# Issuing the paged key and value loads of a decoder step from SyncE's queue instead of GpSimd's

## The chip, the core and the metric

The kernel runs on 1 core of one Trainium2 chip. The metric is device time in microseconds for one launch. Five engines run side by side and meet only at semaphores: TensorE (PE; its weight loads are PEld), VectorE (DVE), ScalarE (ACT), GpSimd (POOL) and SyncE (SP), which computes nothing and issues transfers.

## The reference

One step of a one-layer decoder trunk for 256 prompt tokens and 8 sample tokens together, all in float32. What matters here, cut from the reference:

```python
z = x @ w_in                                   # 2048 x 13316, split among four mixers and the gates
o_a = fox_fn(fq, fk, fv, logf)                 # attention; the sample tokens read a paged cache
#   k_past = cache_k[page_table]  (8 sequences x 8 pages of 128 rows x 4 heads x 128)
#   v_past = cache_v[page_table]; lf_past = cache_logf[page_table]
o_b = s5_mixer(...); o_c = hgrn2_mixer(...); o_d = gmlp_mixer(...)
merged = sum(sigmoid(gate_k) * (o_k @ w_branch[k]) for k in range(4))
x = layer_norm(alpha * x + merged @ w_out)
x = layer_norm(alpha * x + (silu(gate_ff) * up_ff) @ w_ffn_down)   # gate_ff, up_ff = x @ w_ffn_up
```

## The kernel before

All activations lie on chip, features on the partitions, 264 tokens in a row. The weights stream through in chunks of 512 x 256 numbers (512 KB). The first stage, up to about 885 us, has 244 chunks, numbered from 1, in an order set by `_passes()` (w_in, w_branch and two of the S5 mixer's); w_out and the two feed-forward matrices follow in loops with a ring of their own.

A chunk n of the first stage goes through four engines. SP issues its DMA (line 450) into slot `n % 5` of a ring, after chunk n-5 is used. ACT copies it to a rounded high part (line 1017), DVE subtracts to get the low part (line 1373), and PE multiplies: 24 matrix products (lines 631 to 633), 8 times high x high, high x low, low x high. `load_chunk`, `high`, `low` and `chunk` are the functions. Each engine has one program in a fixed order; between chunks it does the mixers' own work, at chunk numbers written in tables (`H_AT`, `S5_AT`) and in calls of `until` and `weights`.

The sample tokens' attention reads 64 pages of the key cache and 64 of the value cache, 256 KB each, four to a unit: 16 units of keys and 16 of values. The tile `kv` has two halves, so unit u may be loaded when unit u-2 is used (semaphore `kv_used`). PE multiplies key unit u just after chunk `K_AT[u]` (line 701) and value unit u just after chunk `V_AT[u]` (line 714). K_AT is 78, 82, 86, 91, 95, 99, 104, 108, 114, 119, 123, 127, 132, 136, 140, 145. V_AT is 154, then 3 more for each unit (4 for the last), up to 200.

In the kernel before, POOL issues these 128 transfers through its software queue. It reads a page number from the tile `pt` into a register (line 565) and issues one DMA (line 567), page after page, each unit as soon as `kv_used` allows. Between value units 1 and 2 it clears the tiles `ptt`, `cum_q` and `cum_k` (lines 591 to 596).

SP, besides its chunks, loads the 64 pages of log-forget values, 2 KB each: two pages behind every chunk from 64 to 95 (`C_LOGF`), each with a page register of its own (line 459) and a small DMA (line 465).

Of the kernel before, what the change touches and what calls it, by code (L numbers as in the profile page):

```python
# [10 lines left out]
ds = bass.ds  # L11
# [95 lines left out]
K_AT = [78 + (13 * u) // 3 + 2 * (u // 8) for u in range(16)]  # L107
V_AT = [154 + (46 * u) // 15 for u in range(16)]
# [96 lines left out]
def trunk(nc, A, O):  # L205
# [3 lines left out]
    def sem(name):  # L209
        if name not in sems:  # L210
            sems[name] = ctx.enter_context(nc.semaphore(name))
        return sems[name]

    def made(name, count):

        return sem("made"), [p[:2] for p in PRODUCTS if p[0] not in LONG].index((name, count - 1)) + 1
# [10 lines left out]
    def told(name, count):  # L227

        for who, names in TOLD.items():
            total = 0  # L230
            for n, (other, by) in enumerate(names):
                if other == name:
                    total += by
                    if total >= count:
                        return sem(who + "_told"), n + 1
            assert not total, (name, count)
        return sem(name), count

    def used(n):
        return sem("used"), n - FIRST + 1  # L240
# [23 lines left out]
    def place(name, shape, dt, off):  # L264
        return nc.alloc_sbuf_tensor_at(name, shape, dt, offset=base + off)
# [12 lines left out]
    kv = place("kv", [P, 2, 4, MIX], F32, at_kv)  # L278
# [29 lines left out]
    def fix(name, shape, dt=F32):  # L308
        n = 4
        for s in shape[1:]:  # L310
            n *= s
        t = place(name, shape, dt, off[0])
        off[0] += (n + 31) // 32 * 32
        assert off[0] <= at_keep, (name, off[0], at_keep)
        return t
# [14 lines left out]
    pt = fix("pt", [1, DEC * N_PAGES], I32)  # L330
# [93 lines left out]
    @block.sync  # L424
    def _(sp):
        w_in = A["w_in"][0]

        def weights_of(n):

            p, kc = CHUNKS[n - FIRST]  # L430
            kind, a, b, _ = PASSES[p]
            k = slice(kc * 512, kc * 512 + 512)
            if kind == "ff":
                return rows(w_in[kc * 1024:kc * 1024 + 1024, FF:FF + P]), 8
            if kind == "mix":
                c = COL[a] + b * COLS
                return rows(w_in[k, c:c + COLS]), CK
            if kind == "gate":
                c = GT + a * D_MODEL + b * COLS
                return rows(w_in[k, c:c + COLS]), CK  # L440
            if kind == "glu":
                return rows(A["s5_w_glu"][0][:, b * COLS:(b + 1) * COLS]), CK
            return rows(A["w_branch"][0, a][:, b * COLS:(b + 1) * COLS]), CK

        def load_chunk(n):
            src, k = weights_of(n)
            if n >= FIRST + RING:
                sp.wait_ge(*used(n - RING))
            dst = w_in_ring[:, n % RING, 1, :].rearrange("p (k c) -> p k c", k=k)
            sp.dma_start(dst, src).then_inc(sem(f"raw{n % RING}"), 16)  # L450

        for q in range(8):
            c = slice(2 * q, 2 * q + 2)
            sp.dma_start(x_t[:, c, :], A["x"][:, c, :]).then_inc(sem(f"x_loaded{q}"), 16)
            if q % 2 == 1:
                load_chunk(FIRST + q // 2)

        def page_register(n):
            return sp.value_load(pt[0:1, n:n + 1], min_val=0, max_val=A["cache_k"].shape[0] - 1)  # L459

        def load_logf(n):

            b, page = n // 8, n % 8
            src = A["cache_logf"][ds(page_register(n), 1)].rearrange("o h s -> (o h) s")
            sp.dma_start(past[b:P:32, page * PAGE:(page + 1) * PAGE], src).then_inc(sem("logf"), 16)  # L465

        for n in range(FIRST + 4, END):
            load_chunk(n)
            if n == C_STATES:
                sp.dma_start(s_smp[:, :, :], A["state_hgrn"]).then_inc(sem("s_smp"), 16)  # L470
            if n == C_STATES_OUT:
                sp.wait_ge(*told("h_smp_done", 1))
                sp.wait_ge(*made("h_os", 1))
                sp.dma_start(O["hgrn_sample"], s_smp[:, :, :]).then_inc(sem("h_store"), 16)
                sp.wait_ge(sem("pt_loaded"), 16)
            if C_LOGF <= n < C_LOGF + 32:
                if n == C_LOGF:
                    sp.wait_ge(*told("past_zero", 1))
                load_logf(2 * (n - C_LOGF))
                load_logf(2 * (n - C_LOGF) + 1)  # L480

        def load_square(w, c0, count, tiles):

            with nc.sync.Fori(0, count) as i:
                for j in range(2 * tiles):
                    n = c0 + j
                    src = w[(j % tiles) * 512:(j % tiles + 1) * 512, ds(i * (2 * COLS) + (j // tiles) * COLS, COLS)]
                    load_again(n, rows(src), i * (2 * tiles) + (n - RING2 + 1))

        def load_again(n, src, freed=None):  # L490
            if freed is not None:
                sp.wait_ge(sem("lo2"), freed)
            sp.dma_start(raw[:, n % RING2, :].rearrange("p (k c) -> p k c", k=CK), src).then_inc(sem(f"raw2_{n % RING2}"), 16)

        w_out = A["w_out"][0]

        def out_source(i, j):
            return rows(w_out[(j % 4) * 512:(j % 4 + 1) * 512, i * 512 + (j // 4) * COLS:i * 512 + (j // 4 + 1) * COLS])

        for j in range(RING2):  # L500

            sp.wait_ge(*used(END - RING + j // 2))
            load_again(j, out_source(0, j))
        for j in range(RING2, 8):
            load_again(j, out_source(0, j), j - RING2 + 1)
        with nc.sync.Fori(1, 4) as i:
            for j in range(8):
                src = w_out[(j % 4) * 512:(j % 4 + 1) * 512, ds(i * 512 + (j // 4) * COLS, COLS)]
                load_again(j, rows(src), i * 8 + (j - RING2 + 1))
        w_up = A["w_ffn_up"][0]  # L510
        with nc.sync.Fori(0, UP_STEPS) as i:
            for j in range(8):
                n = C_UP + j
                src = w_up[(j % 4) * 512:(j % 4 + 1) * 512, ds(i * COLS + (j // 4) * D_FF, COLS)]
                load_again(n, rows(src), i * 8 + (n - RING2 + 1))

        w_down = A["w_ffn_down"][0]
        with nc.sync.Fori(0, 2) as i:
            for j in range(4 * DOWN_CHUNKS):
                n = C_DOWN + j  # L520
                ps, kc = j // DOWN_CHUNKS, j % DOWN_CHUNKS
                src = w_down[kc * 512:(kc + 1) * 512, ds(i * (4 * COLS) + ps * COLS, COLS)]
                load_again(n, rows(src), i * (4 * DOWN_CHUNKS) + (n - RING2 + 1))
        for t4 in range(4):
            sp.wait_ge(*told("y_ready", t4 + 1))
            c = slice(4 * t4, 4 * t4 + 4)
            sp.dma_start(O["y"][:, c, :], yp[:, c, :]).then_inc(sem("stored"), 16)
        sp.wait_ge(sem("stored"), 16 * 4)
        sp.wait_ge(sem("h_store"), 16)
# [3 lines left out]
    def _(pool):  # L533
# [24 lines left out]
        pool.wait_ge(*told("branch3", 1))  # L558
        steps.do(pool.memset(past[:, :], 0.0))
        steps.tell("past_zero")  # L560

        def page_load(cache, n, u, j):
            page = pool.value_load(pt[0:1, n:n + 1], min_val=0, max_val=A["cache_k"].shape[0] - 1)
            src = A[cache][ds(page, 1)].rearrange("o p c -> (o p) c")
            pool.dma_start(kv[:, u % 2, j, :], src).then_inc(sem(f"kv{u % 2}"), 16)

        def load_keys(u):
            half, b = u // 8, u % 8  # L570
            if u == 0:
                pool.wait_ge(sem("h_store"), 16)
            if u >= 2:
                pool.wait_ge(sem("kv_used"), u - 1)
            for j in range(4):
                page_load("cache_k", 8 * b + 4 * half + j, u, j)

        def load_values(u):
            b, half = u // 2, u % 2
            pool.wait_ge(sem("kv_used"), 16 + u - 1)  # L580
            for j in range(4):
                page_load("cache_v", 8 * b + 4 * half + j, u, j)

        pool.wait_ge(sem("pt_loaded"), 16)
        for u in range(16):
            load_keys(u)
        for u in range(2):
            load_values(u)
        pool.wait_ge(*made("h_last", 1))
        pool.wait_ge(*told("h_last", 1))  # L590
        steps.do(pool.memset(ptt[:, :], 0.0))
# [3 lines left out]
        steps.do(pool.memset(cum_q[32:32 + HEADS, :], 1.0))  # L595
        steps.do(pool.tensor_copy(cum_k[0:HEADS, :, :], ident[0:HEADS, 0:HEADS].unsqueeze(2).to_broadcast([HEADS, HEADS, SEQ])))
        steps.tell("cum_zero")
        for u in range(2, 16):
            load_values(u)


    @block.tensor
# [1575 lines left out]
```

## Time and profile before

| | before |
|---|---|
| runs, median (lowest to highest) | 1822.05 us (1821.4 to 1823.84), 3 runs |
| the profiled execution | 1822.05 us, its span 1820.4 us |
| PE busy in the span | 1743.0 us (96%) |
| DVE, ACT, POOL busy | 1028.9 (57%), 780.4 (43%), 80.2 us (4%) |
| SP's queue on the chain that ended last | 3% of the span |
| transfers | 329.60 MB, mean 181 GB/s; POOL's software queue 33.56 MB of them |

The profile shows one execution. Busy time of PE counts matrix products whose ends are modelled and overlap, so short gaps between them don't show. SP does nothing that counts as busy; its work is seen in its timeline, in the lines of its instructions, and in the waits of its queue. "SPq" and "POOLq" are the instruction queues of these engines.

### The profile page before, as it was taken

How to read it: one execution, taken by the hardware profiler on the slowest of the kernel's cores; microseconds unless marked ns; L12 is line 12 of the kernel's file. 1: busy time of each engine (PE TensorE's matmuls, PEld its weight loads, DVE VectorE, ACT ScalarE, POOL GpSimd, SP SyncE). 2: the span in 40 equal slices, each digit the busy share in tenths (PEclk: the TensorE clock that was granted, in tenths of full speed). 3: DMA queues.
4: the chain of work that ended last, by engine and by line, in shares of the span. 5: the costliest groups of instructions: out<-in, count | busy, mean ns of one | idle time of the engine just before them, and what ended most of it. 6: DMA issues, size and time to landing. Idle time of an engine off the chain costs nothing.

```text
span 1820.4 us, 34267 instructions
## 1 busy us (share of the span) xinstructions
PE 1743.0 (96%) x13874; PEld 1678.1 (92%) x13874; DVE 1028.9 (57%) x1214; ACT 780.4 (43%) x844; POOL 80.2 (4%) x153
## 2 busy tenths in 40 slices
PE   6999999998999999999998899999999999999995
PEld 6999898887999988999997899999999999999994
DVE  7877687656747444455555644444444444454544
ACT  4554444374555444344333534344444443333331
POOL 1000000110111211000000000000000000000000
PEclk9999999999999999999998999999999999999997
DMA  6565565675676877666653355555555555555551
GB/s 220 150 195 140 150 213 169 221 223 151 212 212 184 281 243 229 186 176 183 197 180 120 117 183 174 183 174 182 175 182 175 181 177 181 178 185 163 177 171 48
DMA packets 301293, 329.60 MB, mean 181 GB/s; under 512 B 12415, under 2 KB 290435, under 8 KB 300932
## 3 DMA queue, kind: packets, MB, share of 16 engines
q1 hardware_dynamic: 288672, 291.80, 51.7%
q0 software_dynamic: 10240, 33.56, 5.8%
q10 hardware_dynamic: 2276, 2.76, 0.5%
q8 instruction: 75, 1.23, 0.3%
q14 instruction: 30, 0.25, 0.0%
HBM read 322.31 MB, written 5.77 MB: 180 GB/s over the span
## 4 chain that ended last, share of the span: by engine, by line
PE 87%; DVE 4%; SPq 3%; ACT 2%; DMA 2%; issue 1%; DVEq 0%; ACTq 0%
PE ps L952 16%; PE ps L951 16%; PE ps L953 16%; PE ps L631 12%; PE ps L632 11%; PE ps L633 11%; DMA w_in_ring<-in_w_in 1%; SPq L459 1%; PE ps L979 1%; SPq L465 1%; PE ps L849 1%; PE ps L714 1%; DVE w_split L1373 1%; PE ps L701 1%; ACT xh L1326 0%
## 5 line engine op out<-in xcount | busy, mean ns | idle before, releaser
L1961 DVE TENSOR_TENSOR w_lo<-w_raw,w_hi 128x1024 fp32r<-128x1024 f32 x296 | 362.1, 1225 | 415.0 <-ACT w_hi L1287 406.7
L1287 ACT ACTIVATE w_hi<-w_raw 128x1024 fp32r<-128x1024 f32 x296 | 313.8, 1061 | 521.6 <-PE ps L953 518.3
L631 PE MATMUL ps<-xh,w_split 128*128 128x264 f32 x1680 | 489.7, 292 | 29.1 <-DVE w_split L1373 20.3
L632 PE MATMUL ps<-xl,w_split 128*128 128x264 f32 x1680 | 481.4, 287 | 0.0
L633 PE MATMUL ps<-xh,w_split 128*128 128x264 f32 x1680 | 480.6, 286 | 0.0
L1373 DVE TENSOR_TENSOR w_split<-w_in_ring,w_split 128x1024 fp32r<-128x1024 f32 x244 | 298.1, 1224 | 222.1 <-ACT w_split L1017 212.2
L951 PE MATMUL ps<-xh,w_hi 128*128 128x264 f32 x1408 | 402.1, 286 | 10.1 <-DVE xl L2040 10.1
L952 PE MATMUL ps<-xl,w_hi 128*128 128x264 f32 x1408 | 402.7, 286 | 0.0
L953 PE MATMUL ps<-xh,w_lo 128*128 128x264 f32 x1408 | 401.9, 285 | 0.0
L1017 ACT ACTIVATE w_split<-w_in_ring 128x1024 fp32r<-128x1024 f32 x244 | 256.8, 1058 | 330.0 <-DMA w_in_ring<-in_w_in 276.1
L631 PEld LDWEIGHTS ps<-xh,w_split 128*128 128x128 f32 x1680 | 320.6, 191 | 59.0 <-issue 32.7
L632 PEld LDWEIGHTS ps<-xl,w_split 128*128 128x128 f32 x1680 | 320.5, 191 | 0.0
L633 PEld LDWEIGHTS ps<-xh,w_split 128*128 128x128 f32 x1680 | 319.7, 190 | 0.0
L951 PEld LDWEIGHTS ps<-xh,w_hi 128*128 128x128 f32 x1408 | 267.0, 190 | 11.0 <-issue 11.0
L953 PEld LDWEIGHTS ps<-xh,w_lo 128*128 128x128 f32 x1408 | 266.2, 189 | 0.0
L952 PEld LDWEIGHTS ps<-xl,w_hi 128*128 128x128 f32 x1408 | 266.0, 189 | 0.0
L951 PE MATMUL ps<-hh,w_hi 128*128 128x264 f32 x704 | 200.0, 284 | 2.3 <-issue 2.3
L952 PE MATMUL ps<-hl,w_hi 128*128 128x264 f32 x704 | 201.0, 285 | 0.0
L953 PE MATMUL ps<-hh,w_lo 128*128 128x264 f32 x704 | 200.4, 285 | 0.0
L951 PEld LDWEIGHTS ps<-hh,w_hi 128*128 128x128 f32 x704 | 133.1, 189 | 2.5 <-issue 2.5
L953 PEld LDWEIGHTS ps<-hh,w_lo 128*128 128x128 f32 x704 | 133.2, 189 | 0.0
L952 PEld LDWEIGHTS ps<-hl,w_hi 128*128 128x128 f32 x704 | 132.9, 189 | 0.0
(390 smaller groups left out, 1682.0 us busy)
## 6 DMA issues: line engine op xcount, KB each, us to landing
w_in_ring<-in_w_in SPq DMA_DIRECT2D x210, 512.0 KB, 3.7
w_raw<-in_w_ffn_up SPq DMA_DIRECT2D x176, 512.0 KB, 3.5
w_raw<-in_w_ffn_down SPq DMA_DIRECT2D x88, 512.0 KB, 3.5
w_in_ring<-in_w_branch SPq DMA_DIRECT2D x32, 512.0 KB, 3.5
kv<-in_cache_k POOLq DMA_DIRECT2D x64, 256.0 KB, 3.7
kv<-in_cache_v POOLq DMA_DIRECT2D x64, 256.0 KB, 3.9
w_raw<-in_w_out SPq DMA_DIRECT2D x32, 512.0 KB, 4.5
x_t<-in_x SPq DMA_DIRECT2D x8, 264.0 KB, 9.2
```

What stands on the lines that cost most here:

```text
L459: return sp.value_load(pt[0:1, n:n + 1], min_val=0, max_val=A["cache_k"].shape[0] - 1)
L465: sp.dma_start(past[b:P:32, page * PAGE:(page + 1) * PAGE], src).then_inc(sem("logf"), 16)
L631: nc.tensor.matmul(out, w_split[:, slot, 0, c], right_h[:, k, :], start=first, stop=False)
L632: nc.tensor.matmul(out, w_split[:, slot, 0, c], right_l[:, k, :], start=False, stop=False)
L633: ins = nc.tensor.matmul(out, w_split[:, slot, 1, c], right_h[:, k, :], start=False, stop=last)
L951: nc.tensor.matmul(out, w_hi[:, slot, c], rh, start=(first and kk == 0), stop=False)
L952: nc.tensor.matmul(out, w_hi[:, slot, c], rl, start=False, stop=False)
L953: ins = nc.tensor.matmul(out, w_lo[:, slot, c], rh, start=False, stop=(last and kk == CK - 1))
L1017: A_(w_split[:, n % RING, 0, :], w_in_ring[:, n % RING, 1, :], ACT.Copy).then_inc(sem("hi_done"), 1)
L1287: A_(w_hi[:, n % RING2, :], raw[:, n % RING2, :], ACT.Copy).then_inc(sem("hi2"), 1)
L1373: V.tensor_tensor(w_split[:, slot, 1, :], w_in_ring[:, slot, 1, :], w_split[:, slot, 0, :], ALU.subtract).then_inc(sem("lo_done"), 1)
L1961: V.tensor_tensor(w_lo[:, n % RING2, :], raw[:, n % RING2, :], w_hi[:, n % RING2, :], ALU.subtract).then_inc(sem("lo2"), 1)
```

## The change

The page loads move from POOL's program to SP's. POOL's program loses `page_load`, `load_keys` and `load_values` with their calls; its memsets stay. SP's gets the same 32 units, each put behind the issue of a fixed chunk, three before the one after which PE uses the unit. In a unit, the four page registers are now read first, then comes the wait, then the four DMAs. The waits have the same semaphores and values.

```diff
+        def load_keys(u):
+            half, b = u // 8, u % 8
+            pages = [page_register(8 * b + 4 * half + j) for j in range(4)]
+            if u == 0:
+                sp.wait_ge(sem("h_store"), 16)
+            if u >= 2:
+                sp.wait_ge(sem("kv_used"), u - 1)
+            for j, page in enumerate(pages):
+                src = A["cache_k"][ds(page, 1)].rearrange("o d c -> (o d) c")
+                sp.dma_start(kv[:, u % 2, j, :], src).then_inc(sem(f"kv{u % 2}"), 16)
+
+        def load_values(u):
+            b, half = u // 2, u % 2
+            pages = [page_register(8 * b + 4 * half + j) for j in range(4)]
+            sp.wait_ge(sem("kv_used"), 16 + u - 1)
...
             if C_LOGF <= n < C_LOGF + 32:
...
                 load_logf(2 * (n - C_LOGF) + 1)
+            for u in range(16):
+                if n == K_AT[u] - 3:
+                    load_keys(u)
+                if n == V_AT[u] - 3:
+                    load_values(u)
...
-        pool.wait_ge(sem("pt_loaded"), 16)
-        for u in range(16):
-            load_keys(u)
-        for u in range(2):
-            load_values(u)
         pool.wait_ge(*made("h_last", 1))
         pool.wait_ge(*told("h_last", 1))
         steps.do(pool.memset(ptt[:, :], 0.0))
...
-        for u in range(2, 16):
-            load_values(u)
```

Two places on SP's queue show it. The first lies among chunks 64 to 95. L450 issues a chunk, L459 reads a page register (a load and two register instructions), L465 issues a log-forget page. Before, one chunk's turn is:

```order
L450 DMA w_in_ring<-in_w_in 128x4x256 [waits used]
L459 TENSOR_LOAD pt
L459 ISA x2
L465 ISA
L465 DMA past<-in_cache_logf 4x128
L459 TENSOR_LOAD pt
L459 ISA x2
L465 ISA
L465 DMA past<-in_cache_logf 4x128
L450 DMA w_in_ring<-in_w_in 128x4x256 [waits used]
```

After the change, behind chunks 75, 79, 83, 88 and 92, four more register reads and four DMAs of a key page (L470) stand ahead of the next chunk; this is the last read of a unit and what follows it:

```order
L459 TENSOR_LOAD pt
L459 ISA x2
L470 ISA [waits kv_used]
L470 DMA kv<-in_cache_k 128x512
L470 ISA
L470 DMA kv<-in_cache_k 128x512
L470 ISA
L470 DMA kv<-in_cache_k 128x512
L470 ISA
L470 DMA kv<-in_cache_k 128x512
L450 DMA w_in_ring<-in_w_in 128x4x256 [waits used]
```

So the next chunk's issue now stands behind 8 loads and DMAs, and behind a wait for a unit that PE has to use first. The second place is the value stage. Before, SP's queue held chunks alone there:

```order
L450 DMA w_in_ring<-in_w_in 128x4x256 [waits used] x4
L450 DMA w_in_ring<-in_w_branch 128x4x256 [waits used]
L450 DMA w_in_ring<-in_w_in 128x4x256 [waits used] x4
L450 DMA w_in_ring<-in_w_branch 128x4x256 [waits used]
L450 DMA w_in_ring<-in_w_in 128x4x256 [waits used] x4
```

Now a unit of value pages (L478) stands behind every third chunk:

```order
L459 TENSOR_LOAD pt
L459 ISA x2
L478 ISA [waits kv_used]
L478 DMA kv<-in_cache_v 128x512
L478 ISA
L478 DMA kv<-in_cache_v 128x512
L478 ISA
L478 DMA kv<-in_cache_v 128x512
L478 ISA
L478 DMA kv<-in_cache_v 128x512
L450 DMA w_in_ring<-in_w_in 128x4x256 [waits used] x3
```

Three chunks follow each wait for `kv_used` there. POOL's queue keeps only its memsets and masks; PE's, DVE's and ACT's instructions keep their order.

## Rows read from the trace of the kernel before

**Rows 1.** The page: busy time of each engine.
```profile
PE 1743.0 (96%) x13874; PEld 1678.1 (92%) x13874; DVE 1028.9 (57%) x1214; ACT 780.4 (43%) x844; POOL 80.2 (4%) x153
```

**Rows 2.** Waits of SP's queue: total us, times, longest. Whole span, then 275 to 355 us.
```profile
SPq L450 <- PE ps L633: 652.3, 210, 11.8
...
SPq L450 <- PE ps L633: 0.9, 3, 0.4
```

**Rows 3.** Chain of waits between 300 and 356 us: shares by line.
```profile
by line: SPq L459 33.6%; SPq L465 28.2%; issue 12.6%; DMA w_in_ring<-in_w_branch 10.8%; SPq L450 9.7%; PE ps L631 4.0%; PE ps L632 3.7%; PE ps L633 3.7%; PE ps L690 1.9%; PE ps L701 1.7%
```

**Rows 4.** Timeline of SP: start us, duration us, engine, line, operation, count.
```profile
273.50 0.40 SPq L450 DMA_DIRECT2D w_in_ring<-in_w_in  x1
274.85 2.41 SPq L465 DMA_DIRECT2D past<-in_cache_logf  x2
277.32 0.40 SPq L450 DMA_DIRECT2D w_in_ring<-in_w_in  x1
...
350.68 0.40 SPq L450 DMA_DIRECT2D w_in_ring<-in_w_in  x1
...
352.04 2.43 SPq L465 DMA_DIRECT2D past<-in_cache_logf  x2
354.52 0.94 SPq L450 DMA_DIRECT2D w_in_ring<-in_w_in  x2
```

**Rows 5.** Instructions by line: SP's page register, log-forget and chunk DMAs; POOL's page register (ns).
```profile
L459 SPq TENSOR_LOAD <-pt x64: 452/720/1333, 227.9 to 352.7; - x64
...
L465 SPq DMA_DIRECT2D past<-in_cache_logf x64: 577/584/707, 229.3 to 353.9; - x64
...
L450 SPq DMA_DIRECT2D w_in_ring<-in_w_in x210: 367/368/1632, 1.9 to 867.2; - x105
...
L565 POOLq TENSOR_LOAD <-pt x128: 283/290/1178, 260.6 to 735.6; - x128
```

**Rows 6.** Timelines of ACT, DVE and PE: chunk 97's high part, low part, first product.
```profile
360.19 1.06 ACT L1017 ACTIVATE w_split<-w_in_ring 128x1024 fp32r<-128x1024 f32 x1 [0.43 <-DMA w_in_ring<-in_w_in]
...
362.21 2.35 DVE L1373 TENSOR_TENSOR w_split<-w_in_ring,w_split 128x1024 fp32r<-128x1024 f32 x2
...
368.32 0.29 PE L631 MATMUL ps<-xh,w_split 128*128 128x264 f32 x1
```

**Rows 7.** Timeline of ACT between the high parts of chunks 98 and 99.
```profile
362.64 1.28 ACT L1167 ACT_TABLE_LOAD   x1
...
372.65 2.01 ACT L1017 ACTIVATE w_split<-w_in_ring 128x1024 fp32r<-128x1024 f32 x2
```

**Rows 8.** Timeline of PE: first product of chunks 74 and 75.
```profile
280.25 0.59 PE L631 MATMUL ps<-xh,w_split 128*128 128x264 f32 x1 [4.06 <-ACT gate L1037]
...
285.69 0.42 PE L631 MATMUL ps<-xh,w_split 128*128 128x264 f32 x1
```

**Rows 9.** Transfers by line, last number us to landing; then windows (last columns: clock, DMA share, GB/s).
```profile
w_in_ring<-in_w_in SPq DMA_DIRECT2D x210, 512.0 KB, 3.7
...
kv<-in_cache_k POOLq DMA_DIRECT2D x64, 256.0 KB, 3.7
...
250.00:270.00 20.00, 20.00 (x162) 17.12 (x161) 15.44 (x25) 8.99 (x11) 3.91 (x7) 1.00 0.80 285
...
275.00:355.00 80.00, 74.58 (x564) 65.94 (x562) 56.40 (x83) 30.18 (x32) 8.59 (x16) 0.96 0.62 191
...
400.00:450.00 50.00, 42.11 (x325) 38.95 (x325) 32.38 (x33) 25.62 (x28) 5.37 (x10) 0.93 0.54 164
```

**Rows 10.** Chain of waits in the value stage: two value units on PE.
```profile
588.23 1.00 PE ps L714 x8
598.23 1.00 PE ps L714 x8
```

**Rows 11.** Value stage, 560 to 760 us: PE's waits; landing of SP's chunks (L450).
```profile
PE ps L631 <- DVE w_split L1373: 0.2, 1, 0.2
...
DMA to landing us min/median/max: 3.3/3.9/6.4
```

More of the change, by code:

```diff
@@ L459, in page_register @@
             return sp.value_load(pt[0:1, n:n + 1], min_val=0, max_val=A["cache_k"].shape[0] - 1)
+        def load_keys(u):
[12 more added lines that the diff above has]
+            sp.wait_ge(sem("kv_used"), 16 + u - 1)
+            for j, page in enumerate(pages):
+                src = A["cache_v"][ds(page, 1)].rearrange("o s c -> (o s) c")
+                sp.dma_start(kv[:, u % 2, j, :], src).then_inc(sem(f"kv{u % 2}"), 16)
         def load_logf(n):
@@ L560, in _ @@
         steps.tell("past_zero")
[L564 to L582, printed above, removed]
-        pool.wait_ge(sem("pt_loaded"), 16)
-        for u in range(16):
-            load_keys(u)
-        for u in range(2):
-            load_values(u)
         pool.wait_ge(*made("h_last", 1))
```

## The prediction

> **What bounds the kernel now.** First the page: PE is busy 96% of the span and POOL 4% [rows 1], so work taken from POOL gives nothing by itself; the question is what the same work does on SP. Second, the waits of SP's queue. Over the whole span SP waits 652.3 us, 210 times, for PE to free a ring slot, which is what a queue with time to spare looks like. Between 275 and 355 us it waits 0.9 us in 80 [rows 2]. Third, the chain of waits in that stretch: SP's page registers (L459, 33.6%), its log-forget DMAs (28.2%) and its chunk DMAs (9.7%) are 71.5% of it, PE's lines some 15% [rows 3]. While the log-forget pages are loaded, behind chunks 64 to 95, SP has no free time, and the chunks leave at its pace.
>
> Fourth, SP's timeline gives the pace. Chunk 75 is issued at 273.50 and chunk 76 at 277.32: 3.82 us for a chunk and its two pages. The pair of DMAs that starts at 352.04 is the last, so the x2 row at 354.52 holds chunks 96 and 97, and 350.68 is chunk 95. From 273.50 to 354.52 are 21 turns; 21 x 3.82 = 80.2, and the rest, 0.8, is the 0.9 of waiting [rows 2, 4].
>
> PE still isn't stopped by this in the kernel before. Chunk 97, the second of the x2 row, is issued at about 354.96, its high part starts at 360.19, its low part is done at 362.21 + 1.22 = 363.43, and PE comes to it at 368.32 [rows 4, 6]. The slack is 4.9 us. It is all the cover that this stretch has at its end.
>
> **What one page costs SP.** The trace has no key page on SP; the nearest rows are the log-forget page and the chunk. From the end of a chunk's issue (273.90) to the start of the first log-forget DMA (274.85) are 0.95 us: the register read and the address. The pair lasts 2.41 = 0.58 + 1.25 + 0.58, so a register read that follows such a DMA takes 1.25. The DMA itself takes SP 0.37 as a chunk and 0.58 as a log-forget page, and 0.06 lies behind it [rows 4, 5]. The bounds are 0.95 + 0.37 + 0.06 = 1.38 and 1.25 + 0.58 + 0.06 = 1.89 a page. I take 0.95, since in a unit the reads follow one another and only the first comes behind a DMA, and 0.47, the middle of the two DMAs (a key page has a computed address like the one, 128 rows like the other). That is 1.48 a page and 5.9 us a unit; bounds 5.5 and 7.6, of which I hold 6.8 (the plain mean of a log-forget page, 3.42 / 2 = 1.71) for the realistic top.
>
> The page "DMA: Bandwidth & Descriptors" of the Trainium skill (Latency and other measured facts) gives a register load about 600 ns as a floor. POOL's row has 290 ns, below it, and SP's shortest 452 ns [rows 5], so the measurement decides. With 0.6 in place of 0.45 the unit would be 6.5 us, and this sum 3.6 us higher.
>
> **The log-forget stretch.** Units 0 to 4 stand behind chunks 75, 79, 83, 88 and 92, where SP never rests, and unit 5 behind chunk 96, directly ahead of chunk 97. Nothing hides them: 6 x 5.9 = 35.4 us by the issue of chunk 97. Their waits cost nothing more: unit u-2 is used well before (K_AT[u-2] is at most chunk n-5), and the store of the states, which unit 0 waits for, is on its way since chunk 70. Chunk 97's data also has 1 MB of key pages ahead of it in the same queue. At 285 GB/s for a DMA share of 0.80 [rows 9], some 350 GB/s in full, 1 MB takes 3.0 us, of which the four issues cover about 2: 1.0 us more. PE's delay at chunk 97 is 35.4 + 1.0 - 4.9 = **31.5 us** (bounds: 6 x 5.5 - 4.9 = 28, and 6 x 6.8 + 1 - 4.9 = 37).
>
> Two small terms follow from it. After every unit the next chunk comes 3.82 + 5.9 = 9.7 us behind the last, while PE works 3 to 4 us on a chunk, so PE idles some 6 us. Before chunk 74 it idled 4.06 us, and then took 5.4 us for it instead of 3.0 [rows 8] (3.0 is a third of the 9.0 us between two value units, [rows 10]); the granted clock of the stretch is 0.96 [rows 9], so for some 3 us of the 80 it was at the lower of its two levels, 1.2 GHz. The next unit's idle time swallows each such loss but the last: **+2** (0 to 4). And ACT has a block of work from 362.64 to 372.65 between the high parts of chunks 98 and 99 [rows 7], which the slack covers today. With the slack gone, chunk 98 starts on PE at about 403 and chunk 99 can't start before its low part, some 10 + 2.3 us behind the high part of 98: **+1.5** (0 to 5).
>
> **The key stage behind it.** From chunk 97 on SP has time again and refills the ring, five chunks deep. Units 6 to 15 stand behind every fourth or fifth chunk. A unit delays the next chunk by 5.9 + 0.4 less the 3.0 in which SP would have waited anyway, about 3.3, and its landing by 1 more: 4.3, within a cover like the 4.9 of chunk 97. I take **+1** (0 to 8; the top if DVE, which works off the attention of the HGRN2 mixer in the same order, is held up each time).
>
> **The value stage.** Here the wait counts. Unit u-2 is used behind chunk V_AT[u] - 6, and the chunk that follows the load of unit u in SP's queue is V_AT[u] - 2. PE gets from the end of the one to the start of the other in 10.0 us: three chunks and a unit, from 588.23 + 1.0 to 598.23 + 1.0 [rows 10]. In that time now fit: 0.2 for SP to wake, 4 x 0.62 = 2.5 for the DMAs (the registers are read during the wait), 3.9 to landing [rows 11], 1.0 for the pages ahead, 1.06 + 1.22 on ACT and DVE and 0.2 between them: 10.1. So the cover is used up exactly. An excess e over 10.0 costs e / 2 a unit, as each chain spans two units, and there are 14 units. Where ACT or DVE are at other work, e is up to 1.5. I take e = 0.6: **+4** (0 to 10). Today PE waits 0.2 us for low parts there [rows 11].
>
> **What it removes.** POOL's 128 loads end on nothing that PE waits for, so they give 0. PE's idle time that isn't due to chunks, as the 50 - 42.1 = 7.9 us between 400 and 450 us [rows 9], hangs on ACT and DVE, which run in order behind the same late chunks; I let **-2** of it be swallowed (0 to -11).
>
> **The sum.** 31.5 + 2 + 1.5 + 1 + 4 - 2 = +38 us. Everything behind chunk 244 is unchanged. The profiled execution took 1822.05 us, which is also the median: 1860.
>
> **The rivals.**
> 1. The units are cheap and much is swallowed. A page at 1.38, no lost clock, and half of PE's other idle time taken as cover: 28 - 8 = +20, 1842. For it speaks that PE and SP run at nearly the same pace in the stretch; against it that PE's waits there go to ACT and DVE, which are late too.
> 2. The waits for `kv_used` become the bound. If the latency in the value stage is 13 instead of 10 us (three chunks queued behind each wait, 2.6 MB every 10 us), it costs 14 x 1.5 = 21, and with the key stage's 8 and a lump of 6.8 the sum is 37 + 2 + 1.5 + 8 + 21 = +70, 1892. Against it: the registers are read under the wait, and the chunks stand ahead of the next pages.
> 3. SP takes the pages into time that it has. The delay would have to stay within 4.9 us for six units, 0.2 us a page: no change, 1822. No row of SP is so short.
> 4. Faster. The software queue's transfers disturb the chunks' (landing 3.9 in the value stage, 3.3 at best [rows 11]); in one queue they land sooner, and with a page below 0.2 us on SP the idle 7.9 us between 400 and 450 [rows 9] go: 1814. It decides on the cost of a page alone: from 0.2 us upward the stretch at 275 to 355 loses more than this gives.
>
> The same page of the Trainium skill (Issuing engine by pattern) sends simple loads to Sync and calls its hardware queue generally faster, which by itself points to rival 4. Half of it is in this trace: a 256 KB page by POOL lands in 3.7 us, as long as a 512 KB chunk by SP [rows 9]. But nobody waits for that landing.
>
> **How the numbers follow.** The forecast has 0.67, rival 1 0.11, rival 2 0.15, rival 3 0.03 and rival 4 0.04. A measurement here tells about 0.2%, 3.6 us, from no change. Slower is the forecast with rivals 1 and 2, 0.93; the same 0.03; faster 0.04. The forecast's own range by its bounds is +26 to +54. Reaching half of rival 1 and a little toward rival 2, the range is 1842 to 1884.
>
> **What would show it.** In the profile after: SP waits next to nothing for PE from chunk 75 to 97; chunk 97 is issued near 390 instead of 355; a key unit takes SP 5.5 to 6.8 us from chunk issue to chunk issue beyond the pair of log-forget pages; PE waits for low parts (L1373) by some 30 us in that stretch, where it waited for none; the granted clock there falls below the 0.96 of before [rows 9]. In the value stage SP waits for PE's value products ahead of the L478 DMAs, some 3 us a unit, and PE's units lie 10.0 to 10.7 us apart. Behind 885 us both traces run alike, shifted. The prediction is wrong if a page costs SP below 1.2 or above 1.9 us, if the units in the value stage lie 11 us or more apart, or if PE's delay at chunk 97 isn't kept to the end.

## The result and the profile after

The changed kernel takes 1871.43 us (median of 4 runs, 1866.33 to 1877.89), the kernel before 1821.72 us (4 runs). The ratio is 1.0277, with a 95% interval of 1.0256 to 1.03: slower by 50 us. The profiled execution has a span of 1870.1 us, against 1820.4.

The page of the changed kernel, first the busy time of each engine, then the chain that ended last:

```profile
PE 1755.5 (94%) x13874; PEld 1688.5 (90%) x13874; DVE 1027.7 (55%) x1214; ACT 778.7 (42%) x844; POOL 11.5 (1%) x25
...
PE 80%; SPq 5%; DVE 5%; DMA 3%; ACT 3%; issue 2%; DVEq 0%; ACTq 0%
```

No engine has more to compute than in [rows 1], and POOL has nearly nothing. PE's 12.5 us more are for the same 13874 products: its mean granted clock was 0.974 in this execution, 0.983 in that of the kernel before. What grew is the part of the chain that lies on SP's queue (3% before), DMA, DVE and ACT.

The timeline of SP in the changed kernel (start us, duration us, engine, line, operation, count), around key unit 0 and then around unit 5, which stands ahead of chunk 97:

```profile
274.39 0.41 SPq L450 DMA_DIRECT2D w_in_ring<-in_w_in  x1
275.75 2.41 SPq L484 DMA_DIRECT2D past<-in_cache_logf  x2
281.06 1.94 SPq L470 DMA_DIRECT2D kv<-in_cache_k  x4
283.04 0.43 SPq L450 DMA_DIRECT2D w_in_ring<-in_w_in  x1
...
379.85 0.40 SPq L450 DMA_DIRECT2D w_in_ring<-in_w_in  x1
382.86 1.93 SPq L470 DMA_DIRECT2D kv<-in_cache_k  x4
384.83 0.43 SPq L450 DMA_DIRECT2D w_in_ring<-in_w_in  x1
```

The pair of log-forget pages ends at 278.16. Four register reads take until 281.06, 2.90 us, the four DMAs until 283.00, and the next chunk leaves at 283.04. A unit takes SP 4.9 us, not the 5.9 of the forecast. Unit 5, with no log-forget page between it and chunk 96, takes 4.6 (380.25 to 384.83). Chunk 97 leaves at 384.83 and not at 354.96 as in [rows 4]: 29.9 us later. Of these, 0.9 are there at chunk 75 already (274.39 against 273.50); the six units add 29.0, or 4.8 each.

The instructions of two lines of the changed kernel (ns: shortest, median, longest; first and last start):

```profile
L459 SPq TENSOR_LOAD <-pt x192: 260/272/1362, 228.8 to 781.1; - x192
...
L470 SPq DMA_DIRECT2D kv<-in_cache_k x64: 332/344/368, 281.1 to 567.0; - x64
```

Both are shorter than the rows that the forecast went by [rows 5]: the register load has a median of 272 ns, 720 before, and the DMA of a key page takes 344 ns, less than a chunk's 368.

The waits of SP's queue in the whole span, then from 275 to 385 us, then those of PE between 228 and 400 us, then PE's from 600 us to the end of the stage, and last the window of 275 to 355 us (last columns: clock, DMA share, GB/s):

```profile
SPq L450 <- PE ps L627: 474.6, 166, 11.8
SPq L478 <- PE ps L708: 79.0, 14, 11.5
...
SPq L450 <- PE ps L627: 0.5, 2, 0.3
...
PE ps L625 <- ACT gate L1031: 18.1, 4, 6.4
PE ps L625 <- DVE w_split L1367: 8.1, 3, 5.5
...
PE ps L625 <- ACT gate L1031: 6.4, 2, 4.3
PE ps L922 <- DVEq L225: 4.2, 2, 4.0
PE ps L625 <- DVE w_split L1367: 1.6, 3, 0.7
...
275.00:355.00 80.00, 62.49 (x435) 55.11 (x434) 41.76 (x61) 24.12 (x26) 0.00 (x0) 0.87 0.53 159
```

SP has less slack than in [rows 2] (652.3 us before) and a wait that is new: 79.0 us ahead of 14 value units, 5.6 each. In the log-forget stretch it still waits next to nothing, 0.5 us in 110, and no wait for `kv_used` stands ahead of a key unit (L470). And PE waits in the name of ACT's gate more than in that of a chunk's low part, in both stretches, which the forecast had not foreseen.

The two traces laid side by side, chunk by chunk, show where the time goes. This is the start of PE's first product of a chunk, less that in the kernel before, found by counting 24 products a chunk in the trace; the kernels below are those of the experiments:

```
chunk                        97    100    157    194    244   median us
changed kernel             +24.8  +32.3  +33.9  +50.9  +50.9  1871.43
keys on SP                 +24.4  +32.5  +34.8  +34.8  +34.8  1857.31
values on SP                +0.8   +0.1   -0.4  +15.7  +15.7  1837.76
values 1 chunk ahead       +23.6  +31.6  +33.6  +34.8  +34.8  1856.28
values 2 chunks ahead      +22.9  +30.5  +33.5  +36.5  +36.5  1856.72
one register a key unit    +15.4  +21.5  +21.5  +43.6  +43.6  1862.04
log-forget on POOL         -12.8  -12.5  -11.3   +4.4   +4.4  1827.68
  and values 1 ahead       -12.0   -9.8   -5.5   -3.7   -3.7  1815.21
all pages on POOL          -13.0  -12.9  -13.3  -13.3  -13.3  1810.75
early gates, changed       +25.9  +34.3  +36.5  +51.8  +51.8  1869.69
early gates, before         +1.3   -0.1   -0.5   +0.3   +0.3  1822.61
```

In the changed kernel the loss has two places: up to chunk 100, while the log-forget pages are loaded and just behind, and from 157 to 194, the value stage. Between them the traces run nearly alike, and behind them alike, shifted.

### The profile page after: what moved, and what is told of

It is laid out like the page before. It is cut to its first block, busy times and chain, and to the rows that moved or that the text cites. A ratio compares the mean times of both kernels' runs of the same rounds, so it can differ in the third digit from the quotient of the medians.

```text
span 1870.1 us, 34264 instructions
## 1 busy us (share of the span) xinstructions
PE 1755.5 (94%) x13874; PEld 1688.5 (90%) x13874; DVE 1027.7 (55%) x1214; ACT 778.7 (42%) x844; POOL 11.5 (1%) x25
## 4 chain that ended last, share of the span: by engine, by line
PE 80%; SPq 5%; DVE 5%; DMA 3%; ACT 3%; issue 2%; DVEq 0%; ACTq 0%
PE ps L946 15%; PE ps L945 15%; PE ps L947 15%; PE ps L625 10%; PE ps L626 9%; PE ps L627 9%; DMA w_in_ring<-in_w_in 3%; SPq L459 2%; SPq L484 1%; DVE w_split L1367 1%; PE ps L973 1%; PE ps L843 1%; ACT w_split L1011 1%; PE ps L708 1%; DMA w_in_ring<-in_w_branch 1%
```

## The experiments

### Each half of the change alone

Two kernels split the change. In one the keys go to SP and the values stay on POOL (`keys_on_sp`), in the other the reverse (`values_on_sp`). The value pages get two semaphores of their own, `vv0` and `vv1`, since here two kinds of queue would otherwise count up the same one. Keys alone, against the changed kernel:

```diff
-                if n == V_AT[u] - 3:
-                    load_values(u)
...
+            pool.dma_start(kv[:, u % 2, j, :], src).then_inc(sem(f"vv{u % 2}"), 16)
```

> Only the 16 key units move to SP; the 16 value units stay on POOL, with two semaphores of their own. Theory A (two separate costs: SP's time in the log-forget stretch for the keys, the wait for kv_used in the value stage): about +34 us over before, 1856, chunk 158's delay as in the changed kernel (+34) and nothing added behind it. Rival B (the two are one cost, a queue that is late once stays late and the value stage only inherits it): nearly all of the +50 stays here, or much less than 34.

Measured: 1857.31 us, ratio 1.0198 (1.0177 to 1.0219), 37 us over the 1820.22 of before in those runs; in the trace +34.8 at chunk 157 and exactly that behind it.

> Only the 16 value units move to SP, three chunks ahead of their use; the key units stay on POOL. Theory A: about +17 us over before, 1839, all of it between chunks 157 and 194, in a few steps where PE waits for ACT's gate. Rival B (the value stage suffers only because the ring is already late from the key stage): under +5.

Measured: 1837.76 us, ratio 1.0094 (1.0072 to 1.0117), 17.5 us over. The trace has -0.4 at chunk 157 and +15.7 at 194. The halves add up: 37 + 17.5 = 54.5 against 50 by the medians, 34.8 + 15.7 = 50.5 against 50.9 by the traces. Each has its own stretch. Rival B falls: the value stage loses as much with a ring that is not late as with one that is.

### The values: how far ahead

The same instructions in the same number; only the chunk behind which a value unit stands is another.

```diff
-                if n == V_AT[u] - 3:
+                if n == V_AT[u] - 1:
```

> The changed kernel with each value unit issued behind chunk V_AT[u] - 1 instead of V_AT[u] - 3; the same instructions and the same SP time, but unit u-2 is then already used when SP comes to it. Theory A (the wait that holds the chunks behind it is the price in the value stage): the waits of SP before the value DMAs fall from 79 us to under 10, the 17 us shrink to 0 to 4, total +34 to +38 over before, 1856 to 1860. Rival C (SP's issue time of some 4.5 us a unit, or the shared queue, is the price): the 17 us stay, 1871.

Measured: 1856.28 us, ratio 1.0193 (1.0172 to 1.0215). From chunk 157 to 194 the trace loses 1.2 us instead of 17.0. SP's waits on value units are no longer in the list of its waits; the first rows of that list are now:

```profile
SPq L517 <- DVE w_lo L1955: 699.6, 292, 33.4
SPq L450 <- PE ps L627: 536.5, 181, 12.1
SPq L551 <- DVEq L225: 48.4, 4, 41.0
```

SP still issues all 64 value pages, from the same queue, with the same registers. So rival C falls: SP's issue time and the shared queue cost no more than these 1.2 us in the value stage. The price was the wait, with three chunks behind it.

> The changed kernel with each value unit behind chunk V_AT[u] - 2, between the change's 3 and the 1 tried before. Theory A (the time SP stands at kv_used is the price): SP's waits before the value DMAs fall from 79 us by some 3 us a unit to about 40, and the chunk behind is late by 3 us less: the 17 us fall to 2 to 6, 1859 to 1863. Rival C' (a threshold: any wait on SP costs the whole): still above +48, 1868 or more.

Measured: 1856.72 us, ratio 1.0191 (1.0171 to 1.0212). SP waits 26.5 us on 13 value units and the stage loses 3.0 us in the trace. That is less than theory A's range for the total (1859 to 1863) and far from a threshold at the first wait. The cost isn't in proportion to the wait: 0, 26.5 and 79.0 us of it cost 1.2, 3.0 and 17.0. So a first part of it is covered. That the ring is the cover fits these numbers, but no run shows it apart.

### What SP's time costs PE

The first kernel reads one page register a key unit instead of four, and so gives all four DMAs the same page; three of four key pages are left out of the computation. The transfers keep their size and place.

```diff
-            pages = [page_register(8 * b + 4 * half + j) for j in range(4)]
+            pages = [page_register(8 * b + 4 * half)] * 4
```

> The changed kernel with one page register a key unit instead of four; the four DMAs of a unit then all read the first page, so three of four pages of the keys are left out. The transfers keep their sizes, queue and places; SP loses three register reads, some 0.5 us each, 1.5 us a unit. Theory A (SP's time is what PE is delayed by in the log-forget stretch): chunk 97 comes 6 x 1.5 = 9 us sooner than in the changed kernel, the total 8 to 10 us lower, 1862. Rival D' (the 1 MB of key pages ahead of each chunk, or the idle clock, is the price): no change, 1869 to 1872.

Measured: 1862.04 us, 9.4 under the changed kernel's 1871.43, and in the traces chunk 97 comes 9.4 us sooner (+15.4 against +24.8). The timeline of SP shows the unit at 277.77 to 280.86, from the end of the pair to the next chunk:

```profile
275.33 2.44 SPq L484 DMA_DIRECT2D past<-in_cache_logf  x2
279.01 1.79 SPq L470 DMA_DIRECT2D kv<-in_cache_k  x4
280.86 0.42 SPq L450 DMA_DIRECT2D w_in_ring<-in_w_in  x1
```

It takes 3.1 us instead of 4.9. Six times 1.79 is 10.7, of which 9.4 reach PE at chunk 97. The megabyte of key pages is the same, so rival D' falls: in this stretch PE is late by SP's instructions. By chunk 157 the trace stands 12.4 us below the changed kernel's, but the value stage then lost 22.1 us (21.5 to 43.6), more than in the others, 15.3 to 17.0. So the whole trace is 7.3 us sooner, and the medians' 9.4 match chunk 97's by accident. PE's waits don't explain the 5.1 us between 22.1 and 17.0: 13.5 us in this stage, 12.2 in the changed kernel. The granted clock does for the most part. From chunk 157 to 194 it is, in the kernel before, the changed one and this one (third number from the end):

```profile
595.00:732.00 137.00, 137.00 (x1072) 120.62 (x1070) 62.78 (x65) 58.57 (x74) 25.75 (x48) 1.00 0.78 248
...
629.00:783.00 154.00, 141.81 (x1071) 124.40 (x1070) 61.99 (x64) 57.69 (x73) 0.00 (x0) 0.97 0.69 224
...
616.00:776.00 160.00, 146.45 (x1078) 129.06 (x1077) 63.42 (x66) 58.10 (x74) 0.00 (x0) 0.94 0.67 217
```

0.03 of some 157 us is 4.7 us.

### The log-forget pages off SP

The other way round: SP keeps keys and values, and POOL issues the 64 log-forget pages.

```diff
-            if C_LOGF <= n < C_LOGF + 32:
...
+        for n in range(64):
+            load_logf(n)
```

> The changed kernel with the 64 log-forget pages taken from SP's queue and issued by POOL, which is idle. Keys and values stay on SP at their places. Theory A (SP's own time at chunks 64 to 95 is the price of the keys): SP has 3.4 us more a chunk, the 34 us up to chunk 157 fall to 0 to 5 or below zero, the 17 us of the value stage stay: 1835 to 1843. Rival D (the key units cost through their place in the transfer queue or their waits, not through SP's time): the +34 stays in good part, 1860 or more.

Measured: 1827.68 us, ratio 1.0038 (1.0023 to 1.0053). Chunk 157 comes 11.3 us before that of the kernel before, though the key units stand where the change put them. So their cost up to chunk 157 was the conflict with 64 pages of 2 KB, not their waits or transfers; rival D falls. Theory A's range missed on the good side: the kernel before had itself lost some 12 us there. The value stage keeps its loss, 15.7 us.

> Keys and values on SP, the values one chunk ahead instead of three, the log-forget pages on POOL. Theory A: the two prices are separate and both gone; the log-forget stretch gives -12 as in the run with log-forget pages on POOL, the value stage 0 to +1: 1808 to 1812, below the kernel before. If the value stage's loss needs the late ring of the key stage, nothing differs from that, so this run doesn't tell it; it tests the sum.

Measured: 1815.21 us, ratio 0.9958 (0.9943 to 0.9974): faster than before, though not by the 10 to 14 us that were expected. From chunk 97 to 157 this trace gives back 6.5 us (-12.0 to -5.5), where the run before gave back 1.5 with the same program up to chunk 151. So the key units cost something of their own behind the log-forget stretch, between 1.5 and 6.5 us by these two traces, and it differs from run to run. Of the 6.5 us, 2.2 are lost by chunk 100 (-9.8).

> The kernel before with the log-forget pages issued by POOL too: 40 of them ahead of key unit 0, 24 between key units 1 and 2. SP issues chunks alone. Theory A (it is SP's time in that stretch that was dear, also in the kernel before): 10 to 14 us faster than before, 1807 to 1811, equal to or a little below the run with all pages but log-forget on SP. Rival E (what is won there comes from keys on SP's faster queue): no gain, 1818 to 1822.

```diff
+        for n in range(40):
+            load_logf(n)
+        for u in range(2):
+            load_keys(u)
+        for n in range(40, 64):
+            load_logf(n)
```

Measured: 1810.75 us (6 runs, 1806.57 to 1814.05), ratio 0.9937 (0.9919 to 0.9955), 10.6 us faster than the kernel before and the fastest of the study. Rival E falls: the gain comes with POOL's queue as well. SP's waits in the stretch of 265 to 345 us, and the window of it (last columns: clock, DMA share, GB/s):

```profile
SPq L450 <- PE ps L641: 73.2, 24, 4.7
...
265.00:345.00 80.00, 80.00 (x638) 72.08 (x636) 63.34 (x92) 37.60 (x43) 24.04 (x44) 1.00 0.71 224
```

Where SP waited 0.9 us of 80 for PE in [rows 2], it now waits 73.2, and PE runs 638 products in 80 us at a granted clock of 1.00, where it ran 564 at 0.96 in the stretch of [rows 9]. These windows don't hold the same chunks, but the lateness table says the same.

### What PE stands at in the value stage

In the changed kernel the value stage has two large steps, +6.0 us at chunks 175 and 176 and +6.4 at 189 and 190. The timelines of SP, ACT and PE at the first, and the window behind PE's wait:

```profile
691.08 1.93 SPq L478 DMA_DIRECT2D kv<-in_cache_v  x4
693.05 1.53 SPq L450 DMA_DIRECT2D w_in_ring<-in_w_in  x3
...
699.58 1.06 ACT L1011 ACTIVATE w_split<-w_in_ring 128x1024 fp32r<-128x1024 f32 x1 [11.70 <-DMA w_in_ring<-in_w_in]
700.54 0.59 ACT L1031 ACTIVATE gate<-ps 128x528 f32<-128x528 f32 x1
...
689.80 1.07 PE L708 MATMUL ps<-kv,ptt 128*32 128x512 f32 x8
...
701.18 0.59 PE L625 MATMUL ps<-xh,w_split 128*128 128x264 f32 x1 [4.29 <-ACT gate L1031]
...
705.78 1.06 PE L708 MATMUL ps<-kv,ptt 128*32 128x512 f32 x8
...
701.00:705.00 4.00, 3.82 (x19) 3.82 (x20) 0.89 (x1) 3.85 (x11) 0.00 (x0) 0.57 0.03 9
```

SP stands at `kv_used` until 691, when PE has used the value unit of 689.80, then issues four value pages and chunk 176 (693.05). ACT has nothing to do for 11.70 us: its next instruction is chunk 176's high part. Behind it is the evacuation of a gate, whose last products, of chunk 173, were done at 694.0. PE is at chunk 175, whose weights were split at 691.4, and needs the bank that this evacuation frees. So PE isn't short of its own chunk but of one that comes after it. Behind the wait the granted clock is 0.57, near the lower of its two levels, 1.2 GHz: at chunk 176 another 1.6 us are lost with no wait at all.

The test moves the evacuations one chunk forward in ACT's order, from chunk 158 on:

```diff
-            while emptied[0] < len(PASSES) and last_chunk(emptied[0]) <= n - 3:
+            while emptied[0] < len(PASSES) and last_chunk(emptied[0]) <= n - (2 if n > 157 else 3):
```

> The changed kernel; from chunk 158 on, ACT evacuates a pass (the gate's sigmoid out of PSUM) behind the high part of the chunk two after the pass's last one, instead of three. SP's queue and its waits are untouched. Theory F (the value stage's loss is mostly PE waiting for a PSUM bank, since ACT stands at a late chunk's high part with the evacuation queued behind it): PE's waits for L1031 behind 600 us, 6.4 us, go, with the 4 us for the softmax behind them in part; the 17 us of the stage fall to 6 to 12, total 1860 to 1866. Rival G (PE waits for the late chunk itself, the bank is only the name of it): no change, 1869 to 1873.

Measured: 1869.69 us, ratio 1.0271 (1.025 to 1.0292). That is rival G's number, but not its mechanism. The timelines of ACT and PE:

```profile
694.83 0.61 ACT L1031 ACTIVATE gate<-ps 128x528 f32<-128x528 f32 x1 [4.25 <-PE ps L627]
700.11 1.06 ACT L1011 ACTIVATE w_split<-w_in_ring 128x1024 fp32r<-128x1024 f32 x1 [4.67 <-DMA w_in_ring<-in_w_in]
701.19 1.28 ACT L1252 ACT_TABLE_LOAD   x1
...
702.48 0.39 PE L625 MATMUL ps<-xh,w_split 128*128 128x264 f32 x1 [0.86 <-DVE w_split L1367]
710.19 1.09 PE L922 MATMUL ps<-ident,s_sb 128*128 128x128 f32 x4 [4.49 <-DVEq L225]
```

The gate is now out at 695.4, before the late chunk, and PE reaches chunk 176 4.3 us sooner than in the changed kernel. Then it waits 4.49 us for the transposes of the prompt's attention (L922), since their softmax (L1252) also stands behind chunk 176's high part. By chunk 177 the gain is gone (+44.3 against +43.9). PE's waits from 600 us to the end of the stage are now:

```profile
PE ps L922 <- DVEq L225: 8.5, 2, 4.5
PE ps L625 <- DVE w_split L1367: 2.7, 5, 0.9
```

The 6.4 us for the gate are gone, and 4.3 us more for the transposes and 1.1 for the low parts stand in their place. Theory F was right on the gate and wrong on what its removal would bring: more than one thing stands behind a late chunk on ACT, and PE needs each of them. That the softmax is the other one is read from the order of ACT's program; no run moved it.

> The same edit on the kernel before, as a control. Theory F: chunks are not late there, so it gives nothing, 1820 to 1823, or costs a few us as ACT now waits longer for PE. If it gives as much here as on the changed kernel, the run with it there shows nothing about the change.

Measured: 1822.61 us, ratio 1.0008 (0.9991 to 1.0025). The edit does nothing where chunks are in time.

## Why the prediction was right, and where it was not

The sign, the size within the range (1842 to 1884) and the main cause were right. The forecast was 1860, the time is 1871.43. By its own steps, with the profiled executions:

- **What bounds the stretch.** SP's own time at chunks 64 to 95. Confirmed from three sides: less SP time per unit gives PE 9.4 us back at chunk 97 (one register), the small pages taken off SP give 44.8 us (+32.3 to -12.5 at chunk 100, log-forget on POOL), and both kinds of page on POOL give the same.
- **The price of a page** was mis-sized: 1.48 us a page forecast with a floor of 1.38, 1.22 measured (4.9 / 4). The bounds came from register loads and DMAs that alternate; four loads in a row cost 2.90 / 4 = 0.73 each with their register instructions. One of the forecast's signs of being wrong was a page below 1.2: the units behind log-forget pages stay just above it, unit 5 lies below (4.58 / 4 = 1.15).
- **31.5 us at chunk 97** came out as 24.8: 6 x 4.9 = 29.4 and not 35.4. The slack of 4.9 us [rows 6] went as forecast, since 29.9 us of SP lateness less 24.8 is 5.1. The 1 us for the key pages ahead was there in part, and did not reach PE. ACT starts the chunk 5.9 us after its issue instead of 5.2, but DVE now takes it at once, where before it came 1.0 us after ACT's end (362.21 against 361.25). The rows of ACT and DVE:

```profile
390.74 1.06 ACT L1011 ACTIVATE w_split<-w_in_ring 128x1024 fp32r<-128x1024 f32 x1 [6.10 <-DMA w_in_ring<-in_w_in]
...
391.83 1.23 DVE L1367 TENSOR_TENSOR w_split<-w_in_ring,w_split 128x1024 fp32r<-128x1024 f32 x1 [4.88 <-ACT w_split L1011]
```

- **Lost clock and ACT's block,** +2 and +1.5, came out as +7.5 together (24.8 at 97, 32.3 at 100). The mechanism was right: ACT's work between the high parts of chunks 98 and 99 [rows 7] now ends at 403.2, and PE stands 7.22 us at chunk 99 (1.5 us in the kernel before). The part that was missing is what it stands at, again a gate evacuation (L1031) behind two high parts. That makes 5.8 us; the other 1.6 come at chunk 100 with no wait, at a granted clock of 0.67. The row of PE's timeline and the window behind it:

```profile
407.32 0.59 PE L625 MATMUL ps<-xh,w_split 128*128 128x264 f32 x1 [7.22 <-ACT gate L1031]
...
407.00:413.00 6.00, 5.68 (x32) 4.69 (x32) 4.61 (x5) 4.30 (x6) 0.00 (x0) 0.67 0.00 0
```

- **The granted clock** of [rows 9] was read wrongly: a mean of 0.96 over 80 us is 3.2 us lost, so some 6.4 us at the lower level, and not 3. The sign itself, a lower clock, came true: 0.87 in the same window.
- **The key stage** +1, measured +1.6 (32.3 to 33.9).
- **The value stage** +4, measured +17.0. This term failed most. SP's wait was the cause, as the step said, at 5.6 us a unit and not some 3. The sum compared a chunk's arrival with PE's need for that chunk, and allowed 0.3 us a unit, at most 10 us in all. Most of the loss is in three steps (+2.2 at chunk 170, +6.0 at 175 and 176, +6.4 at 189 and 190) where ACT stood at a late chunk with a gate or a softmax behind it. The chunks' own lateness left small steps. In all, PE waits 12.2 us there, and the clock, 0.97 against 1.00, takes some 4.6 of 154. The arrival was mis-sized too: 3.9 us to landing and 1.0 for the pages ahead were allowed, 4.9 in all, and the median of the chunks issued from 600 to 790 us is 6.6:

```profile
DMA to landing us min/median/max: 4.7/6.6/8.9
```

- Two value units 11 us or more apart were another sign of being wrong, and it came: those around chunk 175 start at 689.80 and 705.78, 16.0 us apart.
- **What it swallows** -2, measured none. **What it removes,** 0: keys or values alone on SP gave no gain in any stretch.
- **Behind chunk 244** the delay was kept, as forecast; the span gave 1.2 us less than the +50.9 (49.7). So 24.8 + 7.5 + 1.6 + 17.0 - 1.2 = 49.7.

The two large misses, -6.7 in the first stretch and +13 in the value stage, have opposite signs. That they cancel by half is luck: without the first, the total would have been near 1878. Of the rivals, the second (the waits for `kv_used` become the bound) came nearer in the value stage than the forecast, with +21 for 14 units against 17.0 measured, and only as an addition to it; its total, 1892, is too high. Rival 4's gain did not come. A key page lands in 3.3 us when SP issues it and in 3.7 by POOL [rows 9], but in the value stage the chunks land later, not sooner (6.6 us against 3.9 [rows 11]).

The forecast also weighed a register load of about 600 ns from the Trainium skill ("DMA: Bandwidth & Descriptors", Latency and other measured facts). The median on SP is 272 ns here, so the measurement differs, and the sum by that page would have been further off in this term.

Open is the spread of the key stage (1.5 to 6.5 us) between traces of programs that are equal there, and why the granted clock in the value stage differs between them (0.94 and 0.97).

## What to carry to other kernels

A queue that issues everyone's transfers is an engine with a budget: count its microseconds per turn of the ring before adding to it, as SP's 0.9 us of waiting in 80 said here that there were none left. A wait put on such a queue holds everything behind it, so place a load where its wait is already over (one chunk ahead instead of three: 15 us), not as early as possible. And when one input comes late, look at what stands behind its first use on each in-order engine, since that work, not the input, may be what the bound engine waits for.

## What was not expected of the hardware

SP's register load depends on what stands ahead of it. The rows of L459, with shortest, median and longest in ns: in the changed kernel the four loads of key unit 0, of which the first stands right behind a log-forget DMA; then the load behind the chunk of 274.39, which follows log-forget pages; the load behind the chunk of 283.04, which follows key pages; last the kernel with the log-forget pages on POOL:

```profile
L459 SPq TENSOR_LOAD <-pt x4: 265/268/733, 278.2 to 280.3; - x4
...
L459 SPq TENSOR_LOAD <-pt x1: 457/457/457, 274.8 to 274.8; - x1
...
L459 SPq TENSOR_LOAD <-pt x1: 277/277/277, 283.5 to 283.5; - x1
...
L459 SPq TENSOR_LOAD <-pt x128: 261/264/488, 267.1 to 734.6; - x128
```

A load takes 733 ns right behind a log-forget page and 457 with one chunk between. It takes 265 to 277 behind another load or behind key pages, though their address comes from a register as well, and has a median of 264 where no log-forget page is on SP. Why the small page does this is not shown. The DMA of a 256 KB page takes SP 344 ns and a log-forget page of 2 KB 584 ns [rows 5]: the small transfer is the dearer one to issue. And issuing 64 such pages from SP, 0.13 MB in all, cost the kernel before 10.6 us of its time.
